# The mLSTM stage of a decoder step in another order: maxima and first scores first, sample products on both array corners, divisions in parts, keys spread on GpSimd

## The reference, cut to the part that the change touches

The program computes one step of a hybrid decoder layer: a combined input projection, three groups of heads (mLSTM, RG-LRU, sparse attention), an output projection, cross attention and a mixture of experts. A prompt of 512 tokens and 8 samples of 4 tokens each share all weights. The change lies in the mLSTM heads: 4 heads of 64.

## Time and profile before

| | |
|---|---|
| time, median of 3 runs | 1346.51 us |
| span of the profiled execution | 1340.7 us |
| TensorE busy in the span | 1094.7 us (82%) |
| VectorE busy | 568.9 us (42%) |
| ScalarE busy | 367.9 us (27%) |
| GpSimd busy | 222.3 us (17%) |
| the mLSTM block, first instruction to first of the next block | 268.57 to 357.32 us |
| the block's last DMA issue (`m` of the samples) | 297.77 us |
| mLSTM block from 321.70 to 330.80: TensorE, VectorE busy | 0.09, 8.47 us |
| mLSTM block from 340.70 to 357.30: TensorE, VectorE busy | 9.08, 11.98 us |

### The profile page before, as it was taken

How to read it: one execution, slowest core, us unless ns; L and a number is a source line. 1 busy time by engine, 2 the same in 40 slices (tenths; PEclk the granted TensorE clock), 3 DMA queues, 4 the chain that set the end, 5 groups by cost and what they waited for, 6 DMA issues and landing times. The chain is left out here.

```text
span 1340.7 us, 24918 instructions
## 1 busy us (share of the span) xinstructions
PE 1094.7 (82%) x8854; PEld 814.7 (61%) x8854; DVE 568.9 (42%) x1615; ACT 367.9 (27%) x837; POOL 222.3 (17%) x361
## 2 busy tenths in 40 slices
PE   5899999267779958998998999699986659998890
PEld 4799999143455547876777777279866633333330
DVE  3733335645547721344344344366534432221125
ACT  2300002451037722434343444302160400000002
POOL 2000000000020043532553345000000011111103
PEclk7899999656659977998899999769998859999995
DMA  7134342530174089487877887303252958999815
GB/s 202 33 78 94 78 133 68 207 99 0 35 280 143 1 174 238 117 217 203 212 199 209 211 216 222 81 20 91 70 199 70 356 192 322 418 420 385 355 72 199
DMA packets 176456, 231.98 MB, mean 173 GB/s; under 512 B 76136, under 2 KB 144729, under 8 KB 166953
## 3 DMA queue, kind: packets, MB, share of 16 engines
q1 hardware_dynamic: 150568, 171.13, 40.4%
q0 software_dynamic: 21664, 57.47, 14.2%
q10 hardware_dynamic: 4128, 2.10, 0.9%
HBM read 239.99 MB, written 30.98 MB: 202 GB/s over the span
## 5 line engine op out<-in xcount | busy, mean ns | idle before, releaser
L1408 POOL DMA_DIRECT2D rawc<-in_cache_nsa_kv x144 | 84.6, 588 | 179.6 <-PE bank L1857 134.7
L2948 PE MATMUL bank<-wgu,memtok 128*64 128x512 f32 x320 | 96.0, 623 | 7.1 <-issue 4.1
L1718 DVE COPY ZTs<-bank 128x512 f32<-128x512 f32 x64 | 44.2, 690 | 105.6 <-PE bank L1783 105.6
L273 PE MATMUL bank<-h_high,w_low 128*128 128x272 f32 x384 | 81.1, 293 | 5.2 <-DVE h_low L389 3.0
L273 PE MATMUL bank<-h_high,w_high 128*128 128x272 f32 x384 | 80.7, 292 | 0.0
L273 PE MATMUL bank<-h_low,w_high 128*128 128x272 f32 x384 | 80.4, 291 | 0.0
L1408 POOL DMA_DIRECT2D ring<-in_cache_nsa_kv x128 | 75.1, 587 | 14.5 <-issue 7.4
L1795 PE MATMUL bank<-ZTs,xT 64*128 64x128 f32 x1024 | 64.6, 280 | 0.9 <-DVE ZTs L1718 0.9
L273 PEld LDWEIGHTS bank<-h_high,w_low 128*128 128x128 f32 x384 | 61.3, 191 | 6.5 <-issue 2.8
L2948 PEld LDWEIGHTS bank<-wgu,memtok 128*64 128x64 f32 x320 | 30.7, 144 | 54.5 <-issue 54.5
L1795 PEld LDWEIGHTS bank<-ZTs,xT 64*128 64x128 f32 x1024 | 60.6, 192 | 4.3 <-issue 4.0
(11 more groups left out here) (606 smaller groups left out, 2269.4 us busy)
## 6 DMA issues: line engine op xcount, KB each, us to landing
wdn<-in_exp_w_down SPq DMA_DIRECT2D x32, 1024.0 KB, 19.3
kv<-in_cache_nsa_kv SPq DMA_DIRECT2D x224, 128.0 KB, 3.2
wgu<-in_exp_w_gate SPq DMA_DIRECT2D x20, 1024.0 KB
wgu<-in_exp_w_up SPq DMA_DIRECT2D x20, 1024.0 KB
rawc<-in_cache_nsa_kv POOLq DMA_DIRECT2D x144, 128.0 KB, 3.2
ring<-in_cache_nsa_kv POOLq DMA_DIRECT2D x128, 128.0 KB, 3.0
ring<-in_w_in SPq DMA_DIRECT2D x44, 256.0 KB, 3.7
rows_dram<-zrow POOLq DMA_DIRECT2D x16, 512.0 KB, 14.5
```

The source lines that it names most:

```text
L273: mm = pe.matmul(out, a, c[:, at:at + out.shape[1]], start=start and m == 0, stop=stop and m == 2)
L1408: return eng.dma_start(dst[64 * half:64 * half + 64, :, :, :].rearrange("p a c n -> p a (c n)"), cache[bass.ds(page, 1), :, :, kinds, :].r ...
L1718: copy(ZT[:, :, :, 8 * j:8 * j + 8], z_bank(j)[:, :].rearrange("p (u n c) -> p u c n", u=4, c=16)).then_inc(z_out[who], 1)
L2948: mm = pe.matmul(gemm_big[n % 2][half, :].rearrange("p (m f) -> p m f", m=2), XT[:, n % 2, k, half], w[j][:, :, k, :], start=(k == 0), sto ...
```

The diff, cut (most removed lines are those of the listing above):

```diff
 
                     act.wait_ge(lam_in, 1)
                     act.activation(lam[:, 1, :], lam[:, 0, :], ACT.Exp).then_inc(sp_done, 1)
+                    act.activation(pT[:, T_O:T_O + 2, :], pT[:, T_O:T_O + 2, :], ACT.Sigmoid)
                     n = 0
                     for k in range(2):
...
-            qw = t4("qw", [HD, MLH, TS])
-            nq = t4("nq", [HD, MLH, TS])
-            n0T = t4("n0T", [HD, MLH, NB])
-            C0T = t4("C0T", [HD, MLH, NB, HD])
+            qw = t4("qw", [P, 2, TS])
+            nq = t4("nq", [P, 2, TS])
+            n0T = t4("n0T", [P, 2, NB])
+            C0T = t4("C0T", [P, 2, NB, HD])
...
-            KM = idle[0:TS, 0:2 * TP].rearrange("p (j b d) -> p j b d", j=2, b=NB)
+            KM = t4("KM", [TS, 2, NB, HD])
...
                 def _(pool):
                     pool.memset(phi2[:, :, :], 0.0).then_inc(w2_zero, 1)
 
+                    def spread_keys(h):
+
+                        k, o = h // 2, HD * (h % 2)
+                        pool.tensor_tensor(KM[:, h % 2, :, :],
+                                           toks[:, TK + k, o:o + HD].unsqueeze(1).to_broadcast([TS, NB, HD]),
+                                           const("inb", TS).unsqueeze(2).to_broadcast([TS, NB, HD]), ALU.mult)\
+                            .then_inc(km_ready, 1)
+
+                    for h in range(MLH):
+                        if h >= 2:
+                            pool.wait_ge(cn_mm, h - 1)
+                        spread_keys(h)
+
                 @block.tensor
...
+                    def turn_head(j, out, x, eye):
+                        if j == 0:
+                            return pe.transpose(out, x, eye)
+                        return pe.matmul(out, x, eye, start=True, stop=True)
+
                     pe.wait_ge(ml_in, 16 * 12)
...
-                                          ident[0:NB, 0:NB])
+                    for k in range(2):
+                        for j in range(2):
+                            for b in range(NB):
+                                turn_head(j, work[k][head_rows[j], HD * b:HD * b + HD], Cn[0:HD, 2 * k + j, b, :],
+                                          ident[0:HD, 0:HD])
+                    for k in range(2):
+                        for j in range(2):
+                            h = 2 * k + j
+                            mm = turn_head(j, work[2][head_rows[j], NB * k:NB * k + NB], n0[:, HD * h:HD * h + HD],
+                                           ident[0:NB, 0:NB])
                     mm.then_inc(c0_mm, 1)
...
+                    def limits_wide(k):
+                        pe.matmul(gemm_small[1][:, :], const(f"pair{k}", MLH), emrow[:, 0:TP], start=True, stop=True)\
+                            .then_inc(fin_mm, 1)
+
+                    pe.wait_ge(c0_out, 3)
+                    pe.wait_ge(mx_ready, 1)
                     limits(0)
-                    pe.wait_ge(samp_w, 1)
+                    pe.wait_ge(mx_ready, 2)
+                    columns(av, 0)
                     scores(0)
-                    pe.wait_ge(qw_ready, 1)
+                    pe.wait_ge(rows_ready, 2)
+                    pe.wait_ge(cols_out, 1)
+                    columns(wrow, 1)
+                    for k in range(2):
+                        pe.matmul(gemm_big[1][:, 64 + TS * k:64 + TS * k + TS], const(f"pair{k}", MLH), wcrow[:, :],
+                                  start=True, stop=True)
+                        pe.matmul(gemm_big[1][:, 192 + TS * k:192 + TS * k + TS], const(f"pair{k}", MLH),
+                                  emrow[:, TP:NT], start=True, stop=True)
+                    for h in range(MLH):
+                        mm = pe.matmul(gemm_big[1][0:HD + 1, P + NB * h:P + NB * h + NB],
+                                       const(f"head{h}", MLH)[:, 0:HD + 1], decay[:, :], start=True, stop=True)
+                    mm.then_inc(cols_mm, 1)
                     for h in range(MLH):
                         k, o = h // 2, HD * (h % 2)
-                        num = gemm_small[0][o:o + HD, TS * k:TS * k + TS]
-                        den = gemm_small[1][o:o + HD, TS * k:TS * k + TS]
-                        pe.matmul(num, toks[:, TV + k, o:o + HD], Ws[:, h, :], start=True, stop=False)
-                        for b in range(NB):
-                            pe.matmul(num[:, ST * b:ST * b + ST], C0T[:, h, b, :],
-                                      qw[:, h, ST * b:ST * b + ST], start=False, stop=(b == NB - 1))
-                        pe.matmul(den, const("ones", TS)[:, 0:HD], Ws[:, h, :], start=True, stop=False)
-                        mm = pe.matmul(den, const("ones", HD)[:, 0:HD], nq[:, h, :], start=False, stop=True)
-                    mm.then_inc(samp_done, 1)
+                        s_bank = (gemm_big[0][0:TS, TS * k:TS * k + TS],
+                                  gemm_small[0][0:TS, 192 + TS * k:192 + TS * k + TS])[h % 2]
+                        pe.matmul(s_bank, pT[o:o + HD, T_K + k, TP:NT],
+                                  pT[o:o + HD, T_Q + k, TP:NT], start=True, stop=True)
+                    for h in range(MLH):
+                        mm = pe.matmul(gemm_small[0][0:TS, 256 + TS * h:256 + TS * h + TS],
+                                       const(f"head{h}", MLH)[:, 0:TS], mx[:, TP:NT], start=True, stop=True)
+                    mm.then_inc(samp_mm, 1)
+                    limits_wide(0)
+
+                    def sample_products():
+                        pe.wait_ge(samp_w, 1)
+                        pe.wait_ge(qw_ready, 1)
+                        num = [[gemm_small[0][head_rows[j], TS * k:TS * k + TS] for j in range(2)] for k in range(2)]
+                        den = [[gemm_small[0][head_rows[j], 128 + TS * k:128 + TS * k + TS] for j in range(2)]
+                               for k in range(2)]
+                        for k in range(2):
+                            for j in range(2):
+                                pe.matmul(num[k][j], toks[:, TV + k, head_rows[j]], Ws[:, 2 * k + j, :],
+                                          start=True, stop=False)
+                            for b in range(NB):
+                                for j in range(2):
+                                    pe.matmul(num[k][j][:, ST * b:ST * b + ST], C0T[head_rows[j], k, b, :],
+                                              qw[head_rows[j], k, ST * b:ST * b + ST], start=False, stop=(b == NB - 1))
+                            for j in range(2):
+                                pe.matmul(den[k][j], const("ones", TS)[:, 0:HD], Ws[:, 2 * k + j, :],
+                                          start=True, stop=False)
+                            for j in range(2):
+                                mm = pe.matmul(den[k][j], const("ones")[head_rows[j], 0:HD], nq[head_rows[j], k, :],
+                                               start=False, stop=True)
+                        mm.then_inc(samp_done, 1)
+
                     for n, (k, kt) in enumerate(steps):
                         if n + 1 < len(steps):
                             if kt == QT - 1:
                                 limits(k + 1)
                             scores(n + 1)
-                        if kt == 0 and k:
-                            pe.wait_ge(y_done, k)
                         pe.wait_ge(w_ready, 2 * n + 2)
                         ends = dict(start=(kt == 0), stop=(kt == QT - 1))
+                        if n == 0:
+                            pe.wait_ge(cols_out, 3)
+                            pe.wait_ge(samp_w, 1)
+                        if n == QT:
+                            pe.wait_ge(em_out, 2)
                         for j in range(2):
-                            pe.matmul(gemm_big[0][head_rows[j], P * kt:TP], tok[:, kt, TV + k, head_rows[j]],
+                            pe.matmul(num_bank[k][head_rows[j], P * kt:TP], tok[:, kt, TV + k, head_rows[j]],
                                       W[:, n % 2, j, 0:TP - P * kt], **ends)
+                        if n == QT:
+                            pe.wait_ge(den_taken, 1)
                         for j in range(2):
                             mm = pe.matmul(gemm_big[1][head_rows[j], P * kt:TP], const("ones")[:, 0:HD],
                                            W[:, n % 2, j, 0:TP - P * kt], **ends)
                         mm.then_inc(pv_done, 1)
-
-                    pe.wait_ge(vw_ready, 1)
+                        if n == 0:
+                            pe.wait_ge(em_out, 1)
+                            limits_wide(1)
+                        if n == 1:
+                            sample_products()
+
                     for h in range(MLH):
-                        k, o = h // 2, HD * (h % 2)
-                        for kt in range(QT):
-                            mm = pe.matmul(work[3][0:HD + 1, HD * h:HD * h + HD], vw[:, kt, h, :],
-                                           tok[:, kt, TK + k, o:o + HD], start=(kt == 0), stop=(kt == QT - 1))
-                    mm.then_inc(cp_mm, 1)
```

(171 more changed lines are left out.)

132 lines of the change are left out of this document (23 added, 109 removed).

## The result

The changed kernel takes 1321.12 us, the median of 4 runs (1317.71 to 1327.58), against 1347.09 us before, now the median of 4 (1345.25 to 1348.89). The ratio is 0.9831, with a 95% interval of 0.9803 to 0.9859: 22.8 us less (0.0169 x 1347.09), 19.0 to 26.5 by the interval. The two medians themselves lie 26.0 us apart, inside that interval. The profiled execution of the changed kernel is the slowest of its four, 1325.9 us in the span against 1340.7.

A forecast was written before the change was run, and what follows sets the result against it. The prediction took one 88.7 us stage's chain of TensorE, VectorE and ScalarE as the bound. Savings of 2 + 2 + 3 + 7 + 4 = 18 us gave 1328.5 us, range 1320 to 1337.

The forecast's parts named there:

- the start: Start of the mLSTM block: moving the Sigmoid saves about 2 us, maxima and first scores ahead of row work 2 more.
- the sample products: Four heads' small products, 11.3 us of TensorE at clock 0.50: overlap on opposite corners could save 5.6 us, 3 counted.
- between the pairs: Division chain holding TensorE 9.0 us between head pairs: two numerator banks leave 1.6 us plus squeezed VectorE work; about 7 saved.
- the tail: After the last products, VectorE needs 15.6 us: key spreading moves to GpSimd, TensorE waits partly hide; 4 us net saved.
- time saved in this block comes off the end: Time cut from the 88.7 us stage's engine chain should shorten the whole kernel, unless later transfers absorb it.
- The fear that VectorE becomes the limit of the second pair: Opposing case: VectorE limits the second pair, corners run in turn, later transfers take the rest; 1350 us, no separate chance.
- the Sigmoid: At the start, Sigmoid and table load (2.4 us) move into ScalarE's 8.2 us wait one stage earlier; about 2 us saved.
- the early maxima and scores: At the start, maxima and first scores move ahead of row work; sample operations still wait for rows; 2 us credited.
- key spreading: In the tail, 2.6 us of VectorE's 15.6 us go to GpSimd, part of the 4 us net credited there.

## Why the prediction was right, and where its steps were not

The main cause of the gain is what the change did to TensorE's row of work in the mLSTM block. This block went from 88.75 to 70.85 us, and three things did it. The wait between the two head pairs went away: with the first division whole again and one numerator bank, the second pair took 8.5 us more and TensorE stood still for 9.1 us. The sample products fell from 11.30 to 3.87 us. And TensorE's row of work without a gap begins 9.2 us into the block instead of 15.7, with the first limits, which stood 23.7 us into the block before.

- The forecast was 1328.5 us, range 1320 to 1337, and the kernel took 1321.12: inside, near the fast edge. 18 us were forecast, 22.8 measured (19.0 to 26.5), of which the profiled block shows 17.9. The sum met the block, but by terms that cancel: 4 for the start, 3 for the sample products, 7 between the pairs and 4 in the tail were forecast, and the block shows 3.7 (6.6 of an earlier start, less 2.9 of a longer row behind it), 7.4, 8.3 and 1.5 lost. That 18 met 17.9 is luck: two errors of 4.4 and 5.5 us stand against each other.
- That time saved in this block comes off the end held, as far as the spread lets one see: the rest of the program took 1251.95 us before and 1255.05 after, within the 1247.7 to 1257.9 us that it took over all profiled kernels, and no later transfer took the gain back.
- The division between the pairs, 7 us forecast, is 8.3 in the traces. With it undone alone the block was only 6.0 us longer, since the tail was 2.7 us shorter: the first pair's gating no longer stood in it, and part of its TensorE work ran at a higher clock. That the division held TensorE, and about for how long, was right. How it did so was not quite: the forecast rested on the second numerator bank, but in both kernels with the whole division the hole ended 2.4 and 2.5 us after VectorE had read that bank, with VectorE's first product of scores and decays. The division's place in VectorE's line held TensorE, and the second bank allows another place. The fear that VectorE becomes the limit of the second pair holds only at TensorE's full clock: then VectorE is busy 8.04 of 8.14 us. It costs nothing against before, where the same stretch had 9.0 us of waiting ahead of it.
- The sample products were mis-sized: 3 us forecast, 7.4 measured. The forecast named half of 11.3 us, 5.6, as what overlap could give, and counted 3. Put back ahead of the first step, still alternating and at the same clock of 0.50, they took 5.76 us: the half. With one head after the other in the changed place they took 8.72 us, and 16 instructions in turn took as long (1.09 us) as 32 alternating (1.10 us). By the Trainium skill's page "TensorEngine Tiling (Array Packing)", Key Properties, different tiles can load weights and multiply in parallel; these runs agree, by 1.09 and 1.10 us. The other 1.9 us are the clock, 0.87 instead of 0.50, which the forecast had not counted.
- The start was mis-sized too, and its price is hidden. The forecast gave 2 us for the Sigmoid and 2 for the early maxima and scores, because "the sample operations still wait for the rows". The Sigmoid brought 1.5 us: 2.2 from the move, less 0.7 because VectorE's first two-input row operation took 1.44 us beside GpSimd's key spreading instead of 0.71; with the keys on VectorE it took 0.71 again. The Trainium skill's page "SBUF — State Buffer", Who interferes with whom, says that a VectorE instruction with two SBUF inputs contends with a GpSimd instruction that reads SBUF; the 1.44 and 0.71 us agree. The early limits were worth 5.6 us at the first pair's end, where the forecast had 2: TensorE's work is one row without a gap from there, so its start sets its end, and the rows it waits for fall inside that row. With the limits held back until the rows were ready, the first pair ended 5.6 us later. The block, though, ended only 1.05 us later in the trace, for the second pair and the tail had a higher clock in that execution; by the ratios to before, of four times each, the kernel took 4.3 us more. In the measured total the early start is hidden by a loss that the forecast did not have: up to the first pair's end the rest of TensorE's row took 2.9 us more than before, at a mean clock of 0.57 against 0.63.
- The tail is the step that failed: 4 us less were forecast, and it became 1.5 us longer (16.7 to 18.2). The forecast added up VectorE's work and credited 2.6 us of key spreading. VectorE's work alone did not set this tail: of its 18.2 us VectorE was busy for 13.2 and waited 3.7 for TensorE. TensorE's last product is followed by 3.5 us of waiting for the state rows, which the change put behind the gating; then TensorE, back at clock 0.50, needs 11.0 us in a row (3.67, 3.78 and 3.67 us). Before, the prompt's group (2.11 us) ran ahead of the wait, and behind it only the samples' (7.11 us). With the wait filled by four unread products the groups took 1.93, 2.10 and 1.90 us, and the tail 14.45 us; without the filling it took 16.2 to 18.2 us in four executions that had the same wait. With the keys back on VectorE TensorE waited 1.1 us longer, not 2.6, and the tail was 17.9 us, as TensorE's groups ran at a higher clock (9.6 instead of 11.0 us).
- What is left open: why the second pair got a clock of 0.69 and 0.70 in two executions (the changed kernel's, 10.6 us, and the one with heads in turn, 10.5 us) and 0.92 to 1.00 in four others (8.1 us each). In two of these four, with the tail's wait filled and with the keys on VectorE, TensorE has the same instructions up to there. The profiled execution of the changed kernel is its slowest of four, so its typical block may be nearer 68.4 us (70.85 less 2.5, an estimate) than 70.85. That would be 20.4 of the 22.8 us. No second trace of that kernel was taken.

## What to carry to other kernels

Where a stage is a chain over several engines, look for the engine that works without a gap, and price each move by when it starts that row, what it cuts out of it, and which hole it closes; work taken from another engine beside it is worth less than its length (here 1.1 us of waiting for 2.6 us of key spreading). Many small products with a contraction of 64 are best issued alternately on opposite corners of the array: that halved them at the lower clock (11.30 to 5.76 us), and at the full clock 32 took the time of 16. And a reordering changes the clock that TensorE is granted later on: a wait opened ahead of a TensorE group can cost more than the wait, as behind a 3.5 us wait here work of 6 us took 9 to 11.

## What the runs showed of the hardware

- TensorE's granted clock was 0.50 (1.2 GHz) right behind the sample products, though TensorE was busy for all of the following 9.39 us. The row of small products, 4 or 32 columns each, had begun at the full clock. With the sample products ahead of the first step, the same limits (four instructions of 512 columns) took 1.98 us instead of 3.78.
- A gap of 3.5 us was followed by 11 us of gapless TensorE work at 0.50 in three executions; in a fourth the last group of that work was at the full clock again (9.1 us). With the gap filled the same work took 5.9 us, at or near full speed.
- Instructions identical up to there got different clocks in different executions: 8.14 or 10.62 us for the same stretch. A difference of 2 us in a block like this one can't be read from one trace of each kernel.
- GpSimd's spreading of 32x512 products took 1.03 us where VectorE took 0.62 to 0.68, and it doubled a VectorE operation with two SBUF inputs that ran beside it (0.71 to 1.44 us). The reciprocal of one input that ran beside it in the tail took 1.85 us, against 1.84 us without it.
